# Gated linear part: VectorE makes the key products too, ahead of masked copies of half the columns

**Profiler page.** One profiled execution on the slowest core, in us unless ns is written; L12 is line 12 of the kernel. 1 busy time (PEld: TensorE's weight loads), 2 busy tenths in 40 slices (PEclk: granted clock), 3 DMA queues, 4 the chain that ended last, 5 costly groups with the idle time before them and its releaser, 6 DMA issues. The chain is left out here.

```text
span 2865.7 us, 56621 instructions
## 1 busy us (share of the span) xinstructions
PE 2635.9 (92%) x23456; PEld 2264.1 (79%) x23456; DVE 1875.6 (65%) x1898; ACT 1216.8 (42%) x1577; POOL 594.2 (21%) x389
## 2 busy tenths in 40 slices
PE   7899999999799999999857776999999999699998
PEld 6687888888587788888757676898989999578887
DVE  4755553555756554455468888999999999644443
ACT  5333333434233333333301222888888888411110
POOL 1522222222522322222165453000000000000000
PEclk9999999999899999999989999999999999899999
DMA  7335553333334553333255542333223310522221
GB/s 317 132 121 151 169 162 89 97 109 96 133 125 138 170 169 115 99 96 110 75 208 178 178 143 69 116 105 105 84 82 105 105 46 17 206 96 88 88 88 44
DMA packets 235380, 345.73 MB, mean 121 GB/s; under 512 B 10240, under 2 KB 174464, under 8 KB 216192
## 3 DMA queue, kind: packets, MB, share of 16 engines
q1 hardware_dynamic: 234688, 341.70, 36.7%
q10 hardware_dynamic: 448, 0.53, 0.1%
HBM read 220.55 MB, written 121.63 MB: 119 GB/s over the span
## 5 line engine op out<-in xcount | busy, mean ns | idle before, releaser
L592 PE MATMUL b_ps<-hc_hi,w 128*128 128x512 f32 x3584 | 931.3, 396 | 39.4 <-DVE u L735 19.4
L592 PEld LDWEIGHTS b_ps<-hc_hi,w 128*128 128x128 f32 x3584 | 667.1, 189 | 179.7 <-issue 24.9
L592 PE MATMUL b_ps<-hc_lo,w 128*128 128x512 f32 x1792 | 486.4, 394 | 0.0
L735 DVE TENSOR_TENSOR u<-b_ps,u 128x512 f32<-128x512 f32 x320 | 220.3, 689 | 349.1 <-PE b_ps L592 348.9
L592 PEld LDWEIGHTS b_ps<-hc_lo,w 128*128 128x128 f32 x1792 | 340.8, 190 | 74.1
L1485 DVE TENSOR_TENSOR_SCAN run<-akeep,later_row 128x1024 f32<-128x1024 f32 x144 | 320.7, 2269 | 3.0 <-ACT akeep L1454 3.0
L1454 ACT ACTIVATE akeep<-z_ps 128x1024 f32<-128x1024 f32 x272 | 279.5, 1028 | 74.2 <-PE z_ps L1367 74.2
L1485 DVE TENSOR_TENSOR_SCAN run<-akeep,run,later_row 128x1024 f32<-128x1024 f32 x128 | 293.2, 2332 | 8.8 <-ACT akeep L1454 8.7
L1444 ACT ACTIVATE wt<-t_ps 128x1024 f32<-128x1024 f32 x272 | 279.3, 1027 | 25.2 <-PE t_ps L1381 23.7
L391 POOL TENSOR_TENSOR w_sum<-w_raw 128x512 f32<-128x512 f32 x64 | 86.8, 1356 | 922.5 <-PE b_ps L592 478.5
L1397 PE MATMUL o_ps<-wt,ad 128*64 128x128 f32 x4352 | 267.9, 276 | 0.0
(11 more groups left out here) (164 smaller groups left out, 3301.4 us busy)
## 6 DMA issues: line engine op xcount, KB each, us to landing
w_raw<-in_w_in SPq DMA_DIRECT2D x64, 1024.0 KB, 6.0
o<-s_o SPq DMA_DIRECT2D x16, 1024.0 KB, 6.4
h_raw<-in_w_ada SPq DMA_DIRECT2D x8, 1024.0 KB, 8.4
xg<-in_x SPq DMA_DIRECT2D x4, 2048.0 KB, 15.7
s_gq<-u SPq DMA_DIRECT2D x32, 256.0 KB, 4.9
s_gf<-u SPq DMA_DIRECT2D x32, 256.0 KB, 3.8
s_gk<-sg SPq DMA_DIRECT2D x32, 256.0 KB, 4.2
s_qhi<-sg SPq DMA_DIRECT2D x32, 256.0 KB, 4.5
```

The source lines that it names most:

```text
L592: mm = nc.tensor.matmul(bank[:, :], wt[:, n % 2, j, k * P:(k + 1) * P], ht[:, j, k * 512:(k + 1) * 512], start=(j < 4 and c == 0), stop=(c ...
L735: nc.vector.tensor_tensor(dst, bank[:, :], add, ALU.add).then_inc(sum_ready, 1)
```

**Timings so far.**

| what | value |
| --- | --- |
| median of three runs | 2867.55 us |
| the profiled execution: its own time | 2867.44 us |
| the profiled execution: span | 2865.7 us |
| starts of VectorE's first masked copy in the four turns | 1450.59, 1538.01, 1622.54, 1703.46 us |
| 1500 to 1600 us: busy PE, DVE, ACT, POOL; granted clock | 75.98, 81.82, 29.94, 62.81 us; 0.97 |
| 1600 to 1700 us: the same | 75.24, 84.02, 23.23, 45.61 us; 0.95 |

**Task.**

```python
def hgrn2_mixer(q, f_logit, i, lb):
    # S_t = diag(f_t) S_{t-1} + (1-f_t) i_t^T, o_t = S_t^T q_t
    q = jax.nn.silu(q)
    log_f = jnp.logaddexp(jnp.log(lb), jnp.log1p(-lb) + jax.nn.log_sigmoid(fl))
    k = (1.0 - lb) * jax.nn.sigmoid(-fl)
    ...
    diff = b_[:, :, :, None, :] - b_[:, :, None, :, :]      # b_: cumsum of log_f
    decay = jnp.where(causal, jnp.exp(jnp.where(causal, diff, 0.0)), 0.0)
    scores = jnp.einsum('bhtd,bhsd,bhtsd->bhts', q_, k_, decay)
    o = (jnp.einsum('bhts,bhsv->bhtv', scores, i_)
         + jnp.einsum('bhtd,bhdv->bhtv', q_ * jnp.exp(b_), state))
    k_dec = k_ * jnp.exp(b_last[:, :, None, :] - b_)
    state = jnp.exp(b_last)[..., None] * state + jnp.einsum('bhsd,bhsv->bhdv', k_dec, i_)
```

**Change tried.** VectorE makes the key products right behind the query products of the same level and head, and both stand ahead of the masked copy. GpSimd makes only the totals. For levels 1 to 6 TensorE multiplies with the query columns of later blocks alone, so a head's level takes one PSUM bank of 512 columns in place of two, and the copies of these levels move half the columns. The bank order follows, and the load of the next gates also waits for the first totals.

```diff
@@ -889,8 +889,8 @@
-        BANKS = [2 if s < NLEV - 1 else 4 for s in range(STEPS)]
-        HOME = [2 * (s % 2) if s < NLEV - 1 else 0 for s in range(STEPS)]
+        BANKS = [2] + [1] * (NLEV - 2) + [4] * (STEPS - NLEV + 1)
+        HOME = [0, 2, 3, 0, 1, 2, 3] + [0] * (STEPS - NLEV + 1)
         MM0 = [sum(BANKS[:s]) for s in range(STEPS + 1)]
@@ -914,6 +914,10 @@
             return t[:, e, :].rearrange("p (b s m) -> p b s m", s=2, m=1 << j)[:, :, side, :]
+
+        def later_blocks(v, j):
+
+            return v.rearrange("p c (b s m) -> p c b s m", s=2, m=1 << j)[:, :, :, 1, :]
@@ -938,6 +942,7 @@
                             sp.wait_ge(k_level, count(i, u - 1, KL, 2))
+                            sp.wait_ge(tot_ready, count(i, u - 1, KL, 2))
                         sp.dma_start(f[:, e, :], scr["gf"][0][rows, :]).then_inc(f_in[e], 16)
@@ -981,6 +986,7 @@
                 sp.wait_ge(k_level, count(n_two - 1, 1, KL, 2))
+                sp.wait_ge(tot_ready, count(n_two - 1, 1, KL, 2))
                 for part in range(2):
@@ -1008,7 +1014,16 @@
                                     pe.wait_ge(bank_free[e][b], count(i, u, TURN[STEPS][b], TURN[s][b] + 1))
-                                    if s < NLEV - 1:
+                                    if 0 < s < NLEV - 1:
+                                        for c in range(TB):
+                                            for h in range(2):
+                                                half = slice(c * P + h * HB, c * P + (h + 1) * HB)
+                                                late = q[:, 2 * u + e, half].rearrange("p (b s m) -> p b s m", s=2, m=1 << (s - 1))[:, :, 1, :]
+                                                mm = nc.tensor.matmul(ps[e][b][h * HB:(h + 1) * HB, c * HB // 2:(c + 1) * HB // 2], k[:, e, half],
+                                                                      late, start=True, stop=True)
+                                        mm.then_inc(mm_ready[e], 1)
+                                        continue
+                                    if s == 0:
                                         for r in range(8):
@@ -1047,11 +1062,11 @@
                                     if s == 6:
-                                        src = ps[e][b][:, :].rearrange("p (c n) -> p c n", c=8)
-                                        dst = near[:, e, 8 * (b - HOME[s]):8 * (b - HOME[s]) + 8, :]
-
-                                        nc.scalar.activation(dst[0:32, :, 32:64], src[0:32, :, 32:64], ACT.Copy)
-                                        nc.scalar.activation(dst[64:96, :, 32:64], src[64:96, :, 32:64],
+                                        src = ps[e][b][:, :].rearrange("p (c n) -> p c n", c=TB)
+                                        was = HOME[s - 1] + BANKS[s - 1] - 1
+                                        act.wait_ge(bank_free[e][was], count(i, u, TURN[STEPS][was], TURN[s][was] + 1))
+                                        nc.scalar.activation(near[0:32, e, :, 32:64], src[0:32, :, :], ACT.Copy)
+                                        nc.scalar.activation(near[64:96, e, :, 32:64], src[64:96, :, :],
                                                              ACT.Copy).then_inc(bank_free[e][b], 1)
@@ -1068,7 +1083,7 @@
                                     act.wait_ge(bank_free[e][3], count(i, u, TURN[STEPS][3], TURN[s + 1][3] + 1))
-                                    act.wait_ge(bank_free[e][1], count(i, u, TURN[STEPS][1], TURN[s + 1][1] + 1))
+                                    act.wait_ge(bank_free[e][2], count(i, u, TURN[STEPS][2], TURN[s + 1][2] + 1))
                                     whole = sc[:, e, :].rearrange("p (c n) -> p c n", c=TB)
@@ -1087,19 +1102,6 @@
-                def levels(i, u, first):
-                    for s in range(1, NLEV):
-                        for e in range(2):
-                            j = s - 1
-                            if first:
-                                total(i, u, e, s)
-                            if j > 0:
-                                pool.wait_ge(k_level, count(i, u, KL, 2 * (s - 2) + e + 1))
-                                pool.wait_ge(tot_ready, count(i, u, TL, 2 * (j - 1) + e + 1))
-                            pool.wait_ge(mm_ready[e], count(i, u, MB, MM0[s + 1]))
-                            kk = level_views(k, e, j, 0)
-                            nc.gpsimd.tensor_tensor(kk, kk, pair_tot(e, j, 1), ALU.mult).then_inc(k_level, 1)
-
                 def totals(i, u):
@@ -1110,14 +1112,13 @@
-                levels(0, 0, True)
+                for j in range(1, NLEV):
+                    for e in range(2):
+                        total(0, 0, e, j)
                 totals(0, 1)
-                levels(0, 1, False)
                 with nc.gpsimd.Fori(0, n_two - 1) as i:
                     totals(i, 2)
-                    levels(i, 2, False)
                     totals(i, 3)
-                    levels(i, 3, False)
@@ -1137,17 +1138,7 @@
                             for e in range(2):
-                                if s < NPRED:
-                                    for b in range(HOME[s], HOME[s] + BANKS[s]):
-                                        dve.wait_ge(mm_ready[e], count(i, u, MB, MM0[s] + b - HOME[s] + 1))
-                                        if s == 0 and b == HOME[s]:
-                                            dve.wait_ge(placed[e], count(i, u, 2, 2))
-                                        nc.vector.sem_inc(passed, 1)
-                                        dst = near[:, e, 8 * (b - HOME[s]):8 * (b - HOME[s]) + 8, :]
-                                        nc.vector.copy_predicated(dst, mask[:, s, :].unsqueeze(1).to_broadcast([P, 8, HB]),
-                                                                  ps[e][b][:, :].rearrange("p (c n) -> p c n", c=8)).then_inc(bank_free[e][b], 1)
-                                else:
-                                    dve.wait_ge(mm_ready[e], count(i, u, MB, MM0[s + 1]))
+                                dve.wait_ge(mm_ready[e], count(i, u, MB, MM0[s + 1]))
                                 if s == 0:
@@ -1155,9 +1146,28 @@
                                     if j > 0:
+                                        dve.wait_ge(k_level, count(i, u, KL, 2 * (s - 2) + e + 1))
                                         dve.wait_ge(tot_ready, count(i, u, 2 * (NLEV - 1), 2 * (j - 1) + e + 1))
-                                    qq = level_views(q, 2 * u + e, j, 1)
+                                    qq, kk = level_views(q, 2 * u + e, j, 1), level_views(k, e, j, 0)
                                     nc.vector.tensor_tensor(qq, qq, pair_tot(e, j, 0), ALU.mult).then_inc(q_level, 1)
+                                    nc.vector.tensor_tensor(kk, kk, pair_tot(e, j, 1), ALU.mult).then_inc(k_level, 1)
+                                if s < NPRED:
+                                    for b in range(HOME[s], HOME[s] + BANKS[s]):
+                                        if s == 0 and b == HOME[s]:
+                                            dve.wait_ge(placed[e], count(i, u, 2, 2))
+                                        elif s > 0:
+                                            was = HOME[s - 1] + BANKS[s - 1] - 1
+                                            dve.wait_ge(bank_free[e][was], count(i, u, TURN[STEPS][was], TURN[s][was] + 1))
+                                        nc.vector.sem_inc(passed, 1)
+                                        if s == 0:
+                                            dst = near[:, e, 8 * (b - HOME[s]):8 * (b - HOME[s]) + 8, :]
+                                            nc.vector.copy_predicated(dst, mask[:, s, :].unsqueeze(1).to_broadcast([P, 8, HB]),
+                                                                      ps[e][b][:, :].rearrange("p (c n) -> p c n", c=8)).then_inc(bank_free[e][b], 1)
+                                        else:
+                                            m_ = 1 << (s - 1)
+                                            which = mask[:, s, :].unsqueeze(1).to_broadcast([P, TB, HB])
+                                            nc.vector.copy_predicated(later_blocks(near[:, e, :, :], s - 1), later_blocks(which, s - 1),
+                                                                      ps[e][b][:, :].rearrange("p (c b m) -> p c b m", c=TB, m=m_)).then_inc(bank_free[e][b], 1)
                         for e in range(2):
```

**Outcome.** New time over old: 1.0022, so close to no change.

The changed kernel takes 2873.09 us (median of 15 runs, 2867.8 to 2876.48) against 2866.84 us (15 runs) before: ratio 1.0022, 95% interval 1.0015 to 1.0029, so it is slower by about 6 us where 26 us less were forecast. The profiled execution has a span of 2872.0 us, with a mean granted clock of 0.946 against 0.974.

A forecast was written before the change was run, and what follows sets the result against it. VectorE was taken to set the pace in the gated stage; 5 us saved in each of three turns and 11 in the first made 26 us, giving 2841 us, range 2828 to 2858.

The forecast's parts named there:

- The step that failed: Gated levels: TensorE needs 2.3 us a unit, 128.4 us for 56 units, against a pitch near 3 us.
- strongest way to slower: Gated levels: TensorE granted a lower clock, unit 3.5 us not 2.3, 2884 us in all; slower by over 0.2% had 0.07.
- The prediction's sum: Later turn: level 0 6.9 us, ten units 29.5, last two levels 9.6, then 3.1 to state update: 49 against 54.3.
- what follows the stage stays as it is: Behind the gated stage: state and output steps and what follows unchanged, so the stage's 26 us reach the end.
- the query product: VectorE in the gated levels: 1024 elements take about 1.15 us with GpSimd not multiplying beside it, 2129 ns before.
- The halved masked copy: VectorE, levels 1 to 5: one copy takes 0.66 us, half of 1.33, within about 2.95 us a unit.
- The first turn: Gated stage's first turn, where GpSimd also makes the totals: falls from 60.8 to about 50 us, 11 us gained.

**Why the prediction was wrong.**

The prediction was 2841 us, 26 us less; the kernel came out about 6 us slower. A turn below is the work on two heads, of which the gated stage has four, and a unit is one level of one head within a turn, 64 instructions of TensorE.

**Main cause: with the halved query columns TensorE runs the levels at 1.2 GHz and becomes the bound.** In the changed kernel the granted clock is 0.50 from 1536 to 1576 us of the second turn, with TensorE busy all 40 us. Twelve units take 41.28 us there, 3.4 each, where VectorE needs 2.9 from level 3 on. With all 64 columns put back, and VectorE's new work left as it is, the clock is 1.00, a turn's stretch from its first VectorE instruction to the first state update falls from 55.0 to 50.6 us, and the kernel takes 2845.16 us. The same halved columns with a TensorE instruction stream of equal length take 2863.86 us. With full columns in levels 1 and 2 only, the clock rises to 1.00, falls back to 0.50 after one halved unit, and the time is 2863.17 us. So the halving costs 18.7 us (17.8 of them in the four turns' stretches, 222.1 against 204.3 us), and nearly eats up the 20.1 us that the rest of the change brings: products moved and put ahead of shorter copies (2865.24 to 2845.16).

**The step that failed** was that a unit keeps TensorE's 2.3 us with half the columns, and so stays within VectorE's pitch of about 3 us: it took 3.4. The fall of the clock stood in the prediction as its strongest way to slower, within the 7 in 100 for slower and with a unit of 3.5 us; it is what happened, and its unit was nearly right. Its price of 4 us more in each turn was too high (55.0 against 54.3 us): it set 3.5 us against 3 in every unit, but the first four units of the second turn had taken 3.4 to 4.4 us before. The prediction set the mean clock of 0.97 and 0.95 beside this rival. Those means hid that the clock already fell to 0.50, or close to it, in the wait at the start of each of the four turns and had to come back (0.50 from 1542 to 1546 us before, 1.00 from 1550 on).

**The halving had nothing to give.** A unit takes 2.09 us with 64 columns and 2.06 us with 32 at 2.4 GHz, and at 1.2 GHz an instruction takes about 50 ns with either. The prediction's sum counted no gain from it for TensorE; the shorter copy on VectorE, which it did count, is kept when all 64 columns are multiplied.

**The second cause was not foreseen at all**: the prediction said that what follows the stage stays as it is. The change makes TensorE's gated loop eight instructions shorter (1318 against 1326 in the built program), and its later code moves up. At the two places where the second head group's loop starts over, TensorE now stops twice, the first time for 3.21 and 2.75 us with one matmul between, instead of once for 2.69; the two stretches grow by 7.2 us together. With eight idle semaphore instructions put in behind the gated loop the pause is single again and the kernel takes 2863.86 us, 0.9995 of the kernel before, where the change as it stands takes 1.0022: 0.0027, or 7.7 us. It turns a small gain that the interval does not tell from none into a loss.

The Trainium skill's page "Runtime: NRT & Kernel Launch", section "Instruction fetch mechanics", says that a taken branch to code outside the fetched window forces a fetch before execution can go on. The trace agrees as far as it goes: a pause of 2.7 us where the loop starts over, two when the loop's head lies eight instructions earlier in the code. The fetch itself no run shows.

**What was right.** GpSimd's products had slowed VectorE's: the query product takes 1233 ns after and 2129 before, 1.15 us having been forecast. The Trainium skill's page "SBUF — State Buffer", section "SBUF: two separate sides", has VectorE and GpSimd lock a shared port pair against each other for a whole instruction; these two means agree with it, and no run shows the lock itself. With full columns VectorE is busy for 30.00 of 30 us in the levels, as the sum assumed, and a turn takes 50.6 us where 49 was forecast.

**Terms that were mis-sized.** The halved masked copy was put at 0.66 us. It takes 0.69 us from level 3 on, but 1.29 at levels 1 and 2, where its runs are one and two elements long; that is four units of about 0.4 us beyond the estimate in each turn, 1.6 us in all, which is what 50.6 has over 49. The first turn takes 52.6 us with full columns instead of 50, since its two level 0 products take 3.31 and 2.85 us while GpSimd makes the totals (2.29 and 2.27 in the second turn) and its short copies are mis-sized like the others.

**What stays open.** Halved columns alone, with GpSimd still making the key products, did reach the full clock late in each turn and cost 5 to 6 us (2871.29 against 2865.24). Why the clock stays up there, and falls from 1.00 after one unit when VectorE makes the products, no run settles. In the second turn TensorE's pauses differ: 1.27 to 1.72 us around the falls in both kernels, 0.45 to 1.03 us where the clock stayed at 1.00 with halved columns. But a pause of 1.32 us in the third turn passed without a fall, and with all 64 columns the clock stayed at 1.00 through pauses of 1.25 and 1.41 us. Nor does any run tell which part of the halving matters. It halves the columns, has TensorE read the queries in runs of 1 to 32 columns by level, and writes to one bank in place of two; the clock was at 0.50 in level 6 too, where the run is all 32 columns. The Trainium skill's page "TensorE: Matmul & The Clock Gate", section "What's actually happening", lets the clock follow how busy the engine has been. Here that does not fit if busy is read as instructions in flight: the clock was kept at 1.00 with 24.51 of 36 us busy in the kernel before, and at 0.50 with 40.00 of 40 after.

**What to carry to other kernels.**

Before TensorE's work is thinned out, ask whether it is on the path and what its clock does after each wait: in this kernel the clock fell with work taken from an engine that was not the bound, and streaming columns that nobody reads was worth 18.7 us. Read the clock by stretches of a few us, not by its mean over a stage. When a stage that was not touched gets longer by a few us at its loop, look at TensorE's waits for issue where the loop starts over, and shift the code by a few idle instructions before believing another cause.

**What the runs showed of the hardware that was not expected.**

- TensorE issued matmuls without a pause for 40 us and was granted 1.2 GHz throughout, when each had 32 columns; with 64 columns, and pauses that left it busy for 20.22 of 30 us, it was granted 2.4 GHz. With 32 columns and GpSimd making the key products it was granted 2.4 GHz late in each turn.
- A small fp32 matmul of this kind, with its own weight load, takes the same time with 32 and 64 columns: 2.06 and 2.09 us for 64 instructions at 2.4 GHz, and about 50 ns an instruction with either at 1.2 GHz, so half the clock costs about 1.55 times (50 ns over 32, which is 2.06 us by 64), not two.
- A masked copy of 512 elements from PSUM takes 0.69 us with runs of four to sixteen elements and 1.29 us with runs of one or two.
- Eight instructions' difference in where a loop lies in TensorE's code was worth about 3.6 us each time the loop started over (26.56 against 23.09 and 26.76 against 23.04).
